# One convolution tap moved to ScalarE, and the first branch's gate products computed during the attention and kept in DRAM

## The diff under test

In the first stage, tap 3 of the convolution (the row itself) and the bias are computed by ACT, with one activation (Identity, scale and bias from a column) for each 128x512 tile, where DVE had computed tap 0 and the bias with a tensor_scalar. DVE adds taps 0, 1 and 2, now alternating between the two tiles of a half. ACT's two taps of the next chunk stand before the first half's decays and at the end of ACT's round.

In the attention, from unit 60 on, PE does two matmuls of a g_a product after each unit (320 matmuls in 160 units) into a PSUM bank of their own; every fourth unit DVE copies a finished tile to SBUF, and POOL's queue stores it to DRAM in float32. In the merge, SP's queue loads the 40 tiles back into six buffers, ACT takes the sigmoid from there, and PE computes only g_b, y_a and y_b.

```diff
+    GA_d = dt("GA_d", [8, 128, NTOK], F32, "Internal")
...
-                A.wait_ge(v_conv.h, v_conv.at((c - 2, 1, 1, 3)))
+                A.wait_ge(v_conv.h, v_conv.at((c - 2, 1, 1, 2)))
...
+        def conv_rows(c, h, k2):
+
+            ct = 2 * h + k2
+            if c == SMP:
+                return uc[h][:, k2, 0:128].rearrange("p (s t) -> p s t", s=2), [ubs[:, ct, :, j:j + 64] for j in range(4)]
+            return uc[h][:, k2, :], [ub[c % 2][:, ct, j:j + 512] for j in range(4)]
+
+        def act_tap(c, h):
+
+            if c >= 0:
+                A.wait_ge(g_ucb.h, g_ucb.at((c - 1, h)))
+                A.wait_ge(v_in.h, v_in.at(("ix", c - 1, h)))
+            A.wait_ge(a_out.h, a_out.at(("U", c, 3)))
+            for k2 in range(2):
+                ct = 2 * h + k2
+                out, rows_of = conv_rows(c, h, k2)
+                ins = A.activation(out=out, in_=rows_of[3], func=AF.Identity, bias=cvec[:, ct, 4:5], scale=cvec[:, ct, 3:4])
+            ins.then_inc(a_tap.h, a_tap.up((c, h)))
+
         def dve_conv(c, h):
-            if c >= 0:
-                V.wait_ge(g_ucb.h, g_ucb.at((c - 1, h)))
-                V.wait_ge(v_in.h, v_in.at(("ix", c - 1, h)))
-            V.wait_ge(a_out.h, a_out.at(("U", c, 3)))
+            V.wait_ge(a_tap.h, a_tap.at((c, h)))
             if c == 0:
                 V.wait_ge(g_zero.h, g_zero.at("ub"))
             elif c != SMP:
                 V.wait_ge(g_tail.h, g_tail.at(c - 1))
-            for k2 in range(2):
-                ct = 2 * h + k2
-                if c == SMP:
-                    out = uc[h][:, k2, 0:128].rearrange("p (s t) -> p s t", s=2)
-                    src = [ubs[:, ct, :, j:j + 64] for j in range(4)]
-                else:
-                    out = uc[h][:, k2, :]
-                    src = [ub[c % 2][:, ct, j:j + 512] for j in range(4)]
-                V.tensor_scalar(out=out, in0=src[0], scalar1=cvec[:, ct, 0:1], scalar2=cvec[:, ct, 4:5],
-                                op0=ALU.mult, op1=ALU.add).then_inc(v_conv.h, v_conv.up((c, h, k2, 0)))
-                for j in range(1, 4):
-                    V.wait_ge(v_conv.h, v_conv.at((c, h, k2, j - 1)))
-                    V.scalar_tensor_tensor(out=out, in0=src[j], scalar=cvec[:, ct, j:j + 1], in1=out,
+            for j in range(3):
+                for k2 in range(2):
+                    out, rows_of = conv_rows(c, h, k2)
+                    if j:
+                        V.wait_ge(v_conv.h, v_conv.at((c, h, k2, j - 1)))
+                    V.scalar_tensor_tensor(out=out, in0=rows_of[j], scalar=cvec[:, 2 * h + k2, j:j + 1], in1=out,
                                            op0=ALU.mult, op1=ALU.add).then_inc(v_conv.h, v_conv.up((c, h, k2, j)))
...
                 on(s + 1, act_keys, 2)
+                on(s + 1, act_tap, 0)
                 on(s, act_decays, 0)
                 on(s + 1, act_own_rows)
                 on(s, act_decays, 1)
                 on(s + 1, act_query_gate)
+                on(s + 1, act_tap, 1)
...
+        d_wa = [signal(f"d_wa{i}") for i in range(2)]
+        p_ga = signal("p_ga")
+        v_ga = signal("v_ga")
+        d_ga = [signal(f"d_ga{i}") for i in range(2)]
+        ga = [sb(es2, f"ga{i}", [128, 512]) for i in range(2)]
+        GB = es2.enter_context(nc.psum_tensor("pg", [128, 512], F32))
+
+        gates = [(mt, ci) for mt in range(8) for ci in range(NC)]
+        gate_steps = [(x, kc) for x in range(len(gates)) for kc in range(8)]
+        FIRST_GATE = 60
+        PER_UNIT = 2
+
+        def gate_steps_of(n):
+            a = (n - FIRST_GATE) * PER_UNIT
+            return gate_steps[max(a, 0):max(a + PER_UNIT, 0)]
...
+        def load_first_gates(mt):
+            G.dma_start(out=wga[mt % 2], in_=w_in[:, 2560 + mt * 128:2560 + (mt + 1) * 128].rearrange(
+                "(kc p) n -> p kc n", p=128)).then_inc(d_wa[mt % 2].h, d_wa[mt % 2].up(mt, 16))
+
+        def pool_first_gates():
+            for x, (mt, ci) in enumerate(gates):
+                c0, n = chunks[ci]
+                G.wait_ge(v_ga.h, v_ga.at(x))
+                G.dma_start(out=GA_d[mt, :, c0:c0 + n], in_=ga[x % 2][:, 0:n]).then_inc(d_ga[x % 2].h, d_ga[x % 2].up(x, 16))
+                if ci == NC - 1 and mt + 2 < 8:
+                    load_first_gates(mt + 2)
+
+        def pe_gate_step(x, kc):
+            mt, ci = gates[x]
+            c0, n = chunks[ci]
+            if kc == 0:
+                if ci == 0:
+                    T.wait_ge(d_wa[mt % 2].h, d_wa[mt % 2].at(mt))
+                if mt == 0:
+                    T.wait_ge(d_xn[ci].h, d_xn[ci].at(0))
+                if x:
+                    T.wait_ge(v_ga.h, v_ga.at(x - 1))
+            ins = T.matmul(GB[:, 0:n], lhsT=wga[mt % 2][:, kc, :], rhs=xnH[:, kc, c0:c0 + n], start=kc == 0, stop=kc == 7)
+            if kc == 7:
+                ins.then_inc(p_ga.h, p_ga.up(x))
+
+        def dve_gate_out(x):
+            c0, n = chunks[gates[x][1]]
+            V.wait_ge(p_ga.h, p_ga.at(x))
+            if x >= 2:
+                V.wait_ge(d_ga[x % 2].h, d_ga[x % 2].at(x - 2))
+            V.tensor_copy(out=ga[x % 2][:, 0:n], in_=GB[:, 0:n]).then_inc(v_ga.h, v_ga.up(x))
+
         def load_gates(mt):
             d, i = d_wg[mt % 2], mt % 2
-            G.dma_start(out=wga[i], in_=w_in[:, 2560 + mt * 128:2560 + (mt + 1) * 128].rearrange(
-                "(kc p) n -> p kc n", p=128)).then_inc(d.h, d.up(("a", mt), 16))
...
         def pool_merge_inputs():
+            for mt in range(2):
+                load_first_gates(mt)
             for mt in range(2):
                 load_gates(mt)
...
                     pe_rest(n - 3)
+                for x, kc in gate_steps_of(n):
+                    pe_gate_step(x, kc)
...
                     dve_output(n - 4)
+                for x, kc in gate_steps_of(n - 1):
+                    if kc == 7:
+                        dve_gate_out(x)
                 if n < NU:
                     dve_keep(n)
...
+        gl = [x[:, i * 512:(i + 1) * 512] for x in x1s for i in range(2)]
+        d_gl = [signal(f"d_gl{i}") for i in range(6)]
...
                 Y.dma_start(out=gts[:, i, :], in_=gv[i, :, :]).then_inc(d_gts.h, d_gts.up(i, 16))
+            for x, (mt, ci) in enumerate(gates):
+                c0, n = chunks[ci]
+                if x >= 6:
+                    Y.wait_ge(a_gab.h, a_gab.at(("a", *gates[x - 6])))
+                Y.dma_start(out=gl[x % 6][:, 0:n], in_=GA_d[mt, :, c0:c0 + n]).then_inc(d_gl[x % 6].h, d_gl[x % 6].up(x, 16))
...
-                for what, w in (("a", wga), ("b", wgb)):
-                    ps = take((what, mt, ci), a_gab, (what, mt, ci))
-                    for kc in range(8):
-                        ins = T.matmul(ps[:, 0:n], lhsT=w[i][:, kc, :], rhs=xnH[:, kc, c0:c0 + n], start=kc == 0, stop=kc == 7)
-                    ins.then_inc(p_gab.h, p_gab.up((what, mt, ci)))
+                ps = take(("b", mt, ci), a_gab, ("b", mt, ci))
+                for kc in range(8):
+                    ins = T.matmul(ps[:, 0:n], lhsT=wgb[i][:, kc, :], rhs=xnH[:, kc, c0:c0 + n], start=kc == 0, stop=kc == 7)
+                ins.then_inc(p_gab.h, p_gab.up(("b", mt, ci)))
...
-                for what, out in (("a", sga), ("b", sgb)):
-                    A.wait_ge(p_gab.h, p_gab.at((what, mt, ci)))
-                    A.activation(out=out[x % 2][:, 0:n], in_=bank[place[what, mt, ci]][:, 0:n], func=AF.Sigmoid).then_inc(
-                        a_gab.h, a_gab.up((what, mt, ci)))
+                A.wait_ge(d_gl[x % 6].h, d_gl[x % 6].at(x))
+                A.activation(out=sga[x % 2][:, 0:n], in_=gl[x % 6][:, 0:n], func=AF.Sigmoid).then_inc(
+                    a_gab.h, a_gab.up(("a", mt, ci)))
+                A.wait_ge(p_gab.h, p_gab.at(("b", mt, ci)))
+                A.activation(out=sgb[x % 2][:, 0:n], in_=bank[place["b", mt, ci]][:, 0:n], func=AF.Sigmoid).then_inc(
+                    a_gab.h, a_gab.up(("b", mt, ci)))
```

More of the change, by code:

```diff
@@ L262, in program @@
         v_conv = signal("v_conv")
+        a_tap = signal("a_tap")
         g_ucb = signal("g_ucb")
@@ L521, in pool_tail @@
                 if c >= 1:
-                    G.wait_ge(v_conv.h, v_conv.at((c - 1, 1, 1, 3)))
+                    G.wait_ge(v_conv.h, v_conv.at((c - 1, 1, 1, 2)))
                 G.tensor_copy(out=ub[(c + 1) % 2][:, :, 0:3], in_=ub[c % 2][:, :, 512:515]).then_inc(g_tail.h, g_tail.up(c))
@@ L563, in pool_cast @@
             n = rows(c)
-            G.wait_ge(v_conv.h, v_conv.at((c, h, 1, 3)))
+            G.wait_ge(v_conv.h, v_conv.at((c, h, 1, 2)))
             if c >= 0:
@@ L1145, in program @@
         pool_merge_inputs()
+        pool_first_gates()
         pe_attention()
@@ L1213, in program @@
         taken.clear()
-        gates = [(mt, ci) for mt in range(8) for ci in range(NC)]
         pair = [big4[:, 0:1024], big4[:, 1024:2048], big2[:, :]]
```

## What the kernel has to compute

```python
def hybrid_layer(...):
    xn = rms_norm(x, g_pre_mix)
    proj = xn @ w_in                                 # 1024 x 4608
    q, k, v, u, g_rnn, g_a, g_b = jnp.split(proj, list(SPLITS), axis=-1)
    ...
    o = stick_breaking_attention(q, k_all, v_all, past_len)
    y_a = o.reshape(b, t, D_ATTN) @ w_a_out
    uc, conv_new = causal_conv(u, conv_past, w_conv, b_conv)
    hseq, h_last = rg_lru(uc, h_past, w_r, b_r, w_i, b_i, lam)
    y_b = (hseq * jax.nn.gelu(g_rnn)) @ w_b_out
    mix = (jax.nn.sigmoid(g_a) * y_a + jax.nn.sigmoid(g_b) * y_b) @ w_o
    x = x + rms_norm(mix, g_post_mix)
    hf = jnp.square(jax.nn.relu(rms_norm(x, g_pre_ffn) @ w_up))
    x = x + rms_norm(hf @ w_down, g_post_ffn)

def causal_conv(x, past, w, bias):
    xp = jnp.concatenate([past, x], axis=1)
    t = x.shape[1]
    y = bias + xp[:, 0:t] * w[0]
    for j in range(1, CONV_WIDTH):                   # CONV_WIDTH = 4
        y = y + xp[:, j:j + t] * w[j]
    return y, xp[:, -(CONV_WIDTH - 1):]
```

## Baseline

| what | before |
|---|---|
| time, median of 3 | 2529.47 us (lowest 2527.66 us) |
| the profiled execution | time 2526.99 us, span 2525.3 us on the slowest core |
| spans of the 8 cores | 2512.9 to 2525.3 us |
| PE busy | 1997.6 us (79%) |
| DVE busy | 1854.0 us (73%) |
| ACT busy | 1754.1 us (69%) |
| POOL busy | 369.2 us (15%) |
| granted TensorE clock, by core | 0.959 to 0.965 |
| DMA | 185.97 MB, mean 74 GB/s |

### Profiler output for the unedited kernel

The page is one execution under the profiler, slowest core; times in us unless marked ns, Lnnn a source line. Parts: engine busy times, 40 slices in busy tenths (PEclk is TensorE's granted clock), DMA queues, the critical chain, the costliest instruction groups (busy, mean ns, idle before and its releaser), DMA issues.

```text
span 2525.3 us, 41343 instructions; the slowest of 8 cores (2512.9 to 2525.3 us)
## 1 busy us (share of the span) xinstructions
PE 1997.6 (79%) x11298; PEld 849.9 (34%) x11298; DVE 1854.0 (73%) x2775; ACT 1754.1 (69%) x2445; POOL 369.2 (15%) x398
## 2 busy tenths in 40 slices
PE   4988988887474777766766666666999689999998
PEld 2444444443121222211221211212555344444444
DVE  2699999998786999999999999996444632433445
ACT  2778888886796999999999999997223553111133
POOL 4222222222100000000000000000110023333332
PEclk8999999999687999999999999998999999999999
DMA  9523333332129111111111111111633532222242
GB/s 154 174 86 118 126 115 94 105 93 69 29 54 189 47 43 39 43 38 38 43 43 34 43 38 39 43 34 43 92 38 58 189 109 34 39 46 34 34 150 109
DMA packets 133758, 185.97 MB, mean 74 GB/s; under 512 B 55584, under 2 KB 91424, under 8 KB 131488
## 3 DMA queue, kind: packets, MB, share of 16 engines
q1 hardware_dynamic: 85936, 148.46, 19.1%
q0 software_dynamic: 47600, 34.87, 10.0%
HBM read 169.91 MB, written 48.26 MB: 86 GB/s over the span
## 4 chain that ended last, share of the span: by engine, by line
PE 35%; ACT 22%; issue 18%; DVE 17%; DMA 3%; POOL 2%; SPq 1%; ACTq 1%; DVEq 1%; POOLq 0%
ACT sb_work L1017 12%; PE big L1437 9%; PE big L1417 8%; DVE sb_uc L559 6%; PE big L1273 5%; ACT sb_work L1025 5%; PE big L952 4%; DVE sb_rr L655 2%; PE po L1007 2%; ACT sb_work L1033 2%; PE big L968 1%; DVE sb_uc L555 1%; DVE sb_xn L336 1%; PE big L1277 1%; SPq L902 1%
## 5 line engine op out<-in xcount | busy, mean ns | idle before, releaser
L1017 ACT ACTIVATE sb_work<-big 128x1024 bf16<-128x1024 f32 (+3 forms) x650 | 617.0, 1115 | 21.9 <-PE big L957 21.4
L1074 DVE TENSOR_TENSOR sb_work<-sb_work 128x2048 bf16<-128x2048 bf16 (+3 forms) x325 | 346.4, 1066 | 78.0 <-ACT sb_work L1033 73.5
L1025 ACT ACTIVATE sb_work<-sb_work 128x1024 bf16<-128x1024 bf16 (+3 forms) x325 | 372.8, 1147 | 17.4 <-DVE sb_work L1065 16.8
L1033 ACT ACTIVATE sb_work<-big 128x1024 bf16<-128x1024 f32 (+3 forms) x325 | 360.7, 1110 | 15.1 <-PE big L968 14.7
L952 PE MATMUL big<-sb_QT_all,sb_work 64*128 64x512 bf16 (+3 forms) x1280 | 238.0, 362 | 141.9 <-ACT sb_work L1017 113.3
L1471 ACT ACTIVATE sb_work<-big 128x384 f32<-128x384 f32 (+1 forms) x160 | 84.8, 533 | 281.7 <-PE big L1417 262.6
L968 PE MATMUL big<-sb_work,sb_ntri 128*128 128x512 bf16 (+3 forms) x650 | 178.1, 356 | 112.1 <-ACT sb_work L1025 111.3
L1520 DVE TENSOR_TENSOR sb_work<-sb_work,big 128x512 f32<-128x512 f32 x144 | 98.3, 687 | 216.8 <-PE big L1437 216.6
L980 PE MATMUL big<-sb_work,sb_nutri 128*128 128x512 bf16 (+3 forms) x616 | 168.2, 355 | 100.9 <-ACT sb_work L1033 99.5
L1039 DVE TENSOR_SCALAR sb_work<-sb_work 128x2048 bf16<-128x2048 bf16 (+3 forms) x325 | 200.9, 618 | 37.7 <-ACT sb_work L1017 34.4
L1400 POOL TENSOR_TENSOR sb_OT_all<-sb_work 128x384 bf16<-128x384 f32 (+1 forms) x160 | 152.8, 962 | 378.0 <-ACT sb_work L1471 378.0
(11 more groups left out here) (189 smaller groups left out, 3250.1 us busy)
## 6 DMA issues: line engine op xcount, KB each, us to landing
sb_work<-KV_d SPq DMA_DIRECT2D x160, 256.0 KB, 2.5
sb_work<-xT SPq DMA_DIRECT2D x8, 2048.0 KB, 10.2
sb_xT<-xT SPq DMA_DIRECT2D x8, 2048.0 KB, 10.2
KV_d<-sb_kvc SPq DMA_DIRECT2D x32, 512.0 KB, 5.1
X_d<-sb_x1s SPq DMA_DIRECT2D x17, 512.0 KB, 3.4
sb_xt<-xown SPq DMA_DIRECT2D x16, 512.0 KB, 4.2
y_own<-sb_work SPq DMA_DIRECT2D x12, 512.0 KB, 3.5
sb_work<-w_in POOLq DMA_DIRECT2D x40, 128.0 KB, 15.5
```

The costliest lines, as they stand in the source:

```text
L1017: A.activation(out=ee[n % 5][:, g, :, lo:512], in_=ZZ[:, g, :, lo:512], func=AF.Exp).then_inc(a_e.h, a_e.up((n, g)))
L1025: A.activation(out=lb[n % 2][:, :, lo:512], in_=pp[n % 2][:, :, lo:512], func=AF.Ln, bias=1.0).then_inc(a_l.h, a_l.up(n))
L1033: A.activation(out=ab[n % 2][:, :, lo:512], in_=XX[:, :, lo:512], func=AF.Exp).then_inc(a_x.h, a_x.up(n))
L1074: V.tensor_tensor(out=ww[n % 2][:, :, :, lo:512], in0=ee[n % 5][:, :, :, lo:512], in1=stick, op=ALU.mult).then_inc(v_w.h, v_w.up(n))
```

## Expected

It took DVE as nearly always busy in the first stage, ACT as the attention's limit and PE as never idle in the merge: 2529.5 - 30 + 12 - 57 = 2455 us, between 2418 and 2490 us 8 times in 10.

## Measured

Faster: a run takes 1.3% less time than it did.

The changed kernel takes 2497.03 us in the median against 2529.47 us before; the ratio is 0.9873, with a 95% interval of 0.9845 to 0.9902. The profiled execution took 2495.97 us, with a span of 2494.7 us. The gain is clear of the noise, 32 us, and under half of the 75 us forecast. Some runs fall in a slower state of the chip, and all ratios and intervals here use the other runs alone.

The account below looks back on a forecast made before the run.

Parts of the forecast that it names:

- I charge 0.3 us each, 12 us: Attention: PE's first matmul of a tile waits for DVE's copy from the one bank, 40 times, 0.3 us each.
- not over 4: Attention: a unit lasts over 4 us, of which PE's added matmuls take 0.4 us.
- The rival named in the prediction: Attention: no room; copies with PE behind them delay ACT 0.6 us in 160 units, 96 us, about 2539 us; no separate chance.
- the load has room: Attention: 320 matmuls, some 63 us, stand where PE waits for ACT; 40 copies, 27 us, take DVE from 92% to 96%.
- I charge 6 us of stalls: Merge: 8.9 MB loaded back, weights due in two thirds of the time, first tile behind three gains loads: 6 us.
- 63 us by the sum: Merge: half of 640 gate matmuls of 126.3 us go, 63 us.
- The forecast was 30 us: First stage: 1.5 to 2.4 us per chunk come through, 30 us saved over 16 chunks.
- the 0.69 us: First stage: ACT gets 4 activations per chunk of about 0.69 us, some 2.6 us.
- the 2.6 taken off DVE: First stage: 4 tensor_scalars of 0.56 us leave DVE per chunk, 2.6 us with the gap to the next operation.
- the forecast's 1.5 to 2.4: First stage: us expected to come through per chunk of about 35 us.
- the three engines close to the period: First stage: after the change ACT, DVE and PE all stand close to the period, so 1.5 to 2.4 us per chunk come through.

Follow-up runs that it names:

- the tap alone: The kernel before with only the convolution's tap of the row itself moved to ACT, gate products left in the merge: 2507.79 us, ratio 0.9893.

## Looking back

### Why the prediction was wrong

The forecast was 2455 us, with a range of 2418 to 2490 us; the measured time, 2497.03 us, lies above it.

**The main cause of the outcome.** The change took 27 us from the first stage and 44 us from the merge, and gave 36 us back in the attention. Of those 36 us, 34 come from one PSUM bank. PE's first matmul of each gate tile must wait for DVE's copy of the tile before, 1.3 us in each of 39 places (50.7 us), and it waits with the attention's own sums behind it in PE's queue; then, at 16 of these waits, PE runs at half the clock for some 3 us. ACT, the limit of this stage, stands idle before its last exponential for 44.7 us in place of 15.1. With the same matmuls, copies and stores, but one unit left free between two tiles so that the copy is done in time, the attention takes 1112.6 us in place of 1146.4 and the kernel 2466.75 us in place of 2497.03.

**The step that failed: "I charge 0.3 us each, 12 us".** The prediction named the wait for the single bank and mis-sized it threefold: 36.4 us over 40 tiles is 0.9 us each. It gave no reason for the 0.3 us. The copy comes after DVE's weights of the unit, which start at the same moment as PE's last matmuls ahead of the gate product, both behind ACT's last exponential; so PE pauses for about the weights and the copy together, less its own 0.5 us (1.3 us in the mean, 1.8 at most). A unit has less room for this than the prediction had it: 3.4 us (1110 us over 325 units) and not over 4. In addition the clock fell at 16 of the 39 pauses: the two sums behind one of them took 1.06 us where 0.59 is usual. ACT's idle time splits between the two kinds of pause, 17.1 us behind those with a fall and 14.1 behind those without. On this the Trainium skill says, in TensorE: Matmul & The Clock Gate, What's actually happening, that "the default state is throttled, and activity releases the throttle"; the trace agrees in that the granted clock was 1.00 before one pause and 0.51 after it, and 1.00 over 200 us in the variant that leaves a unit free.

The rival named in the prediction, that PE waiting behind DVE's copies delays ACT, was the right mechanism with the wrong count: it put 0.6 us in each of 160 units, 96 us, and the runs show 0.9 us once in each of 40 tiles.

**Right about the attention: the load has room.** That 320 matmuls fit into PE's idle time, and 40 copies into a DVE that was busy for 92%, held: without the wait they cost 2.6 us in all (1.5 us by the medians of the cores).

**The merge: "I charge 6 us of stalls".** Half the gate matmuls went, 63 us by the sum; 43.8 us were gained, so the charge should have been 19. PE waited 10.3 us for gate weights and ran at half clock around the waits, 15.9 us of the 40 steps in place of 4.4: 8 matmuls took 3.57 us in place of 1.89. The prediction saw that the weights must come in two thirds of the time, but not what stands ahead of them in their queue, the loads of w_o, w_up and w_down, which are not needed until the 40 steps are over and took 25.7, 25.5 and 33.2 us to land (17.8, 12.3 and 16.3 before). With these issued later the 40 steps took 126.6 us in place of 134.7, and one wait of 3.8 us remained. So of the 13 us that the merge fell short on the slowest core, 8 are the order in this queue, and by the medians of the cores (133.7 to 121.5 us) it is 12, all that the merge fell short there. The charge was also meant for the first tile's load, behind three others: ACT waited 12.3 us for it, mostly during the barrier, and PE not at all.

**The first stage: a third less than forecast, and near it on one core by luck.** The forecast was 30 us. On the slowest core it was 27 with the whole change and 25 with the tap alone, by the medians of the eight cores 20 and 21. DVE lost 4 operations per chunk as forecast, and ACT became the busiest engine (101.85 of 110 us, 90.89 before). The costliest rows from 300 to 600 us of the changed kernel:

```profile
L570 DVE SCALAR_TENSOR_TENSOR sb_uc<-sb_ub,sb_cvec,sb_uc 128x512 f32<-128x512 f32 x103 | 87.7, 917 | 5.9 <-ACT sb_uc L556 5.9
...
L556 ACT ACTIVATE sb_uc<-sb_ub,sb_cvec 128x512 f32<-128x512 f32 x34 | 26.7, 862 | 0.0
L600 ACT ACTIVATE sb_rr<-big,sb_cvec 128x512 f32<-128x512 f32 x36 | 25.7, 714 | 0.1
```

DVE now waits for ACT's tap (5.9 us), and ACT's wait ahead of L600, the second half's gates, is 0.1 us where it was 35.3. The tap takes 862 ns, not the 0.69 us taken from an activation that has only a bias per partition. The round, from one start of DVE's convolution to the next:

```profile
393.28 4.05 DVE L570 SCALAR_TENSOR_TENSOR sb_uc<-sb_ub,sb_cvec,sb_uc 128x512 f32<-128x512 f32 x6
398.08 6.21 DVE L570 SCALAR_TENSOR_TENSOR sb_uc<-sb_ub,sb_cvec,sb_uc 128x512 f32<-128x512 f32 x6 [0.74 <-ACT sb_uc L556]
...
427.24 4.06 DVE L570 SCALAR_TENSOR_TENSOR sb_uc<-sb_ub,sb_cvec,sb_uc 128x512 f32<-128x512 f32 x6
```

It is 33.96 us (35.2 before), so 1.2 us per chunk came through of the 2.6 taken off DVE, below the forecast's 1.5 to 2.4. 16 times this is 20 us, which is what the medians show; the slowest core's 16 rounds gave 18.7 us, and its other 8 lie ahead of the first (4.9 us) and behind the last (3.2). The forecast had the three engines close to the period, and ACT's tap at 0.69 us was a term that was too small; whether this alone sets the new period was not tried.

### What to carry to other kernels

Work that fills an engine's idle time should not wait in that engine's queue: one wait in the filler holds up the critical operations queued behind it. Look at what the wait stands behind on the other engine as well; here the copy came after the longest operation of DVE's round. With a single PSUM bank, leave enough work between the last matmul of a tile and the first of the next for the copy to be done; here one free unit was worth 30 us. When a stage becomes a quarter shorter, look at what stands in its DMA queues ahead of what it needs first, and issue last what is needed last. And read a stage's gain from all cores: taken from the slowest core of each run, it was 27 us in the first stage and 8 us for the late loads, where the medians of the cores show 20 and 12.

### What the runs showed of the hardware that was not expected

PE's clock fell to the 1.2 GHz level at 16 of 39 pauses of 1.1 to 1.8 us, and was back about 3 us later each time. Ahead of the one shown PE had been busy for 8.5 of 10.5 us. At the other 23 it stayed up, one of 1.30 us among them, and what tells the two apart was not tried. Over 200 us of the attention the mean granted clock was 0.95 with such pauses and 1.00 without.

Filler without waits did not cost clock but gave some: in the stretch from 835 to 1495 us the slowest core's clock fell 6 times in the kernel before (24 us at the lower level) and never in the variant with the gate matmuls and a free unit between tiles.

An activation over 128x512 from SBUF with scale and bias both taken from a column took 862 ns in the mean from 300 to 600 us (801 at the least), against 714 ns for a sigmoid from PSUM with a bias column alone. The Trainium skill, ScalarE: Activation LUTs, What ACT_TABLE_LOAD costs, gives 186 ns plus 0.833 ns per element, and 93 ns more for each such column operand; for two and 512 elements the estimate is 799 ns, and the shortest one of the trace agrees.
